# Moving two taps per block from ScalarE and GpSimd to VectorE in the last pair of a depthwise convolution

### What is the reference?

```python
def conformer_conv_mixer(h, w_in, w_dw, b_dw, ln_g, ln_b, w_out):
    u = h @ w_in                                  # (2048, 1024) @ (1024, 6144)
    a, b, gate = jnp.split(u, 3, axis=-1)
    v = a * jax.nn.sigmoid(b)
    v = causal_dwconv(v, w_dw) + b_dw             # 31 taps for each channel
    v = layernorm(v, ln_g, ln_b)
    return (jax.nn.silu(v) * jax.nn.silu(gate)) @ w_out

x = x + conformer_conv_mixer(rmsnorm(x, norm_g), ...)
return rmsnorm(x, final_g)
```

### Which lines change?

In the last of the eight pairs ScalarE makes 12 products per block instead of 14, and VectorE does 19 taps instead of 17. GpSimd's additions follow from the products: 12 instead of 14 for the pair's two blocks, each block's last one the fold.

```diff
-ACT_TAPS = (14,) * 8
+ACT_TAPS = (14,) * 7 + (12,)
 DVE_TAPS = tuple(TAPS - taps for taps in ACT_TAPS)
 ADDS = tuple(taps // 2 for taps in ACT_TAPS)
```

### Where does the old version spend its time?

The page is one execution under the profiler, slowest core; times in us unless marked ns, Lnnn a source line. Parts: engine busy times, 40 slices in busy tenths (PEclk is TensorE's granted clock), DMA queues, the critical chain, the costliest instruction groups (busy, mean ns, idle before and its releaser), DMA issues.

```text
span 247.9 us, 3844 instructions; the slowest of 8 cores (245.9 to 247.9 us)
## 1 busy us (share of the span) xinstructions
PE 222.7 (90%) x1234; PEld 195.6 (79%) x1234; DVE 200.6 (81%) x436; ACT 189.3 (76%) x370; POOL 161.9 (65%) x146
## 2 busy tenths in 40 slices
PE   6699899998999999999999999499199889999990
PEld 6478788987989899899899897388069768888770
DVE  0238704999998998999999999999966999988453
ACT  2207999969889999999999996898956686775221
POOL 0430169984999999999999999999967500000000
PEclk9979999999999999999999999999959999999996
DMA  6999989969959979989988793325305599100022
GB/s 116 299 323 351 306 169 261 301 160 214 274 128 254 217 201 231 220 220 219 202 237 188 170 315 81 120 85 146 108 1 188 190 254 334 56 0 1 3 85 85
DMA packets 13269, 45.30 MB, mean 183 GB/s; under 512 B 1600, under 2 KB 1856, under 8 KB 13248
## 3 DMA queue, kind: packets, MB, share of 16 engines
q1 hardware_dynamic: 11232, 37.71, 50.2%
q0 software_dynamic: 2016, 7.34, 16.9%
HBM read 44.00 MB, written 1.05 MB: 182 GB/s over the span
## 4 chain that ended last, share of the span: by engine, by line
PE 29%; POOL 27%; issue 23%; ACT 8%; DVE 7%; DMA 3%; SPq 1%; DVEq 0%; POOLq 0%; ACTq 0%
POOL pacc L853 22%; PE u L1000 12%; PE u L948 8%; PE u L938 6%; POOL pacc L857 4%; DMA x_sb<-xT_dram 3%; ACT prod L541 3%; ACT w_hi L496 2%; POOL w_lo L841 2%; DVE h L729 1%; DVE h_lo L735 1%; DVE w_lo L630 1%; PE bc_ps L971 1%; DVE y_lo L787 1%; DVE conv L780 1%
## 5 line engine op out<-in xcount | busy, mean ns | idle before, releaser
L853 POOL TENSOR_TENSOR pacc<-pacc,prod 128x512 f32<-128x512 f32 x96 | 124.7, 1471 | 3.9 <-ACT prod L541 2.7
L695 DVE SCALAR_TENSOR_TENSOR acc<-v,wdw,acc 128x256 f32<-128x256 f32 x256 | 103.7, 482 | 0.0
L541 ACT ACTIVATE prod<-v,wdw 128x256 f32<-128x256 f32 x192 | 82.6, 501 | 7.5 <-POOL pacc L853 7.2
L938 PE MATMUL u<-h,w_raw 128*128 128x256 f32 (+1 forms) x320 | 74.8, 391 | 3.8 <-ACT sig L511 3.4
L938 PEld LDWEIGHTS u<-h,w_raw 128*128 128x128 f32 x320 | 60.1, 190 | 15.5 <-ACT sig L511 3.8
L948 PE MATMUL u<-h_hi,w_hi 128*128 128x286 f32 (+1 forms) x208 | 62.7, 302 | 1.0 <-DVE w_lo L630 1.0
L948 PE MATMUL u<-h_hi,w_lo 128*128 128x286 f32 (+1 forms) x208 | 60.8, 293 | 0.0
L948 PE MATMUL u<-h_lo,w_hi 128*128 128x286 f32 (+1 forms) x208 | 60.7, 292 | 0.0
L496 ACT ACTIVATE w_hi<-w_raw 128x1024 fp32r<-128x1024 f32 x42 | 43.3, 1049 | 1.0 <-PE u L948 0.6
L948 PEld LDWEIGHTS u<-h_hi,w_hi 128*128 128x128 f32 x208 | 39.3, 189 | 2.0 <-DVE w_lo L630 1.5
L948 PEld LDWEIGHTS u<-h_lo,w_hi 128*128 128x128 f32 x208 | 39.1, 188 | 0.5
(11 more groups left out here) (81 smaller groups left out, 219.7 us busy)
## 6 DMA issues: line engine op xcount, KB each, us to landing
w_raw<-w_in_dram SPq DMA_DIRECT2D x48, 512.0 KB, 8.1
w_raw<-w_out_dram SPq DMA_DIRECT2D x16, 512.0 KB, 4.0
w_lo<-w_in_dram POOLq DMA_DIRECT2D x14, 512.0 KB, 7.8
x_sb<-xT_dram SPq DMA_DIRECT2D x4, 288.0 KB, 7.6
rows<-x_rows_dram SPq DMA_DIRECT2D x2, 512.0 KB, 9.0
out_dram<-rows SPq DMA_DIRECT2D x4, 256.0 KB, 2.1
fin_g<-final_g_dram SPq DMA_DIRECT2D x1, 512.0 KB, 7.6
wdw<-w_dw_dram SPq DMA_DIRECT2D x1, 248.0 KB, 9.2
```

Source lines behind the costliest of these rows:

```text
L541: nc.scalar.activation(dst, tap(c, k), ACT.Copy, scale=weight(c, k)).then_inc(prod_ready, 1)
L695: nc.vector.scalar_tensor_tensor(out=a, in0=tap(c, k), scalar=weight(c, k), in1=a, op0=ALU.mult, op1=ALU.add)\
L853: nc.gpsimd.tensor_tensor(total, total, part(prod, fill % PROD, 2 * TOK), ALU.add)\
L938: last = nc.tensor.matmul(to, w_raw[:, at:at + P], hk(h if i >= HEAD_GATES else xg, k, lo), start=k == 0, stop=k == KD - 1)
```

### How fast was the old version?

| what | before |
|---|---|
| median of 3 runs | 249.58 us (248.84 to 255.84) |
| profiled execution | 249.67 us, span 247.9 us on its slowest core |
| TensorE busy | 222.7 us (90%) |
| VectorE busy | 200.6 us (81%) |
| ScalarE busy | 189.3 us (76%) |
| GpSimd busy | 161.9 us (65%) |
| GpSimd's additions, L853 | 96, 1471 ns each |
| VectorE's taps, L695 | 256, 482 ns each |
| ScalarE's products, L541 | 192, 501 ns each |
| chain that ended last | PE 29%, POOL 27% (pacc L853 alone 22%), issue 23%, ACT 8%, DVE 7% |

### Faster or slower?

The kernel now needs 1.1% more time.

The changed kernel took 252.31 us in the median (251.78 to 255.55) against 249.58 us, a ratio of 1.0109 with a 95% interval of 1.0087 to 1.0132: slower by 1.1%. The profiled execution took 251.85 us, with a span of 250.1 us on its slowest core, core 4.

The account below looks back on a forecast made before the run. GpSimd ended last before; after, VectorE's totals behind the added taps were to hold TensorE's sums: 1.04 us plus up to 0.5 us of clock, +1.0 to +1.5 us on 249.4 us, giving 250.6 us, range 249.2 to 251.9 us.

Parts of the forecast that it names:

- GpSimd ends about 2.5 us sooner and VectorE's gap is filled: Last pair: two additions fewer end GpSimd's folds near 179.1 us; four taps, 1.58 us, fill VectorE's 1.57 us idle.
- The totals behind the taps set TensorE's start: Last pair: VectorE's last total follows the added taps, TensorE's two matmuls wait for it, and pair 7's sums follow them.
- Size of this delay, 1.04 us: TensorE's sums of pair 7 start at 183.14 us, when the totals' matmuls end, instead of 182.10 us: 1.04 us later.
- Up to 0.5 us more for the clock: Half clock after TensorE resumes lasts correspondingly later, so the sums' last part and next projection lose up to 0.5 us.
- the end moves with them: After pair 7's sums, mean, variance and output matmuls form one chain without slack, so the end moves: +1.0 to +1.5 us.
- The rest of the kernel as before: Outside the last pair no term was added; the sum was put on 249.4 us, the middle of three undisturbed times.
- the forecast mechanism: Last pair: totals moved 1.58 us behind VectorE's added taps delay TensorE's sums and the end, +1.0 to +1.5 us.

Follow-up runs that it names:

- first load: The changed kernel as first measured against the kernel before: 252.31 us against 249.58 us in the median, ratio 1.0109.
- third load: The changed kernel loaded again without an edit, beside the kernel before: 256.43 us against 256.12 us, ratio 1.000; no core at full clock.

### Why the prediction missed, and by which step

The main cause of the measured 2.7 us is not in the last pair but in the head of the program, which the change leaves as it is. On the slowest core of the profiled execution 1.57 us of the 2.17 us between the spans arose ahead of 32 us: TensorE's granted clock was at half for 6.8 us there in the changed kernel and for 3.4 us in the kernel before, and VectorE's first gated unit (its product `v` of the first block) came at 31.64 us in place of 30.07 us. TensorE worked without a gap over the stretch that made the difference, 9.45 us in place of 7.80 us for the same matmuls. Only 0.60 us came from the first gated unit to the end, and 0.35 us in the mean of 20 and 18 cores whose mean granted clock was above 0.945 ("at full clock").

Point by point, with times counted from VectorE's last gated unit, just ahead of the last pair's taps:

- *GpSimd ends about 2.5 us sooner and VectorE's gap is filled*: right. VectorE's last tap ended 20.09 us after the last gated unit in place of 18.53 us, 1.56 us later (forecast 1.58 us), its idle 1.6 us ahead of the merges was gone, and GpSimd's folds were done before it.
- *The totals behind the taps set TensorE's start*: right, and shown by an experiment. TensorE's sums over the last pair started 22.94 us after the last gated unit in place of 22.14 us. With the totals of squares put eight taps ahead of the end, and nothing else changed, they started after 21.67 us.
- *Size of this delay, 1.04 us*: it measured 0.80 us. The forecast took the end of TensorE's two matmuls over the totals for the time at which the next could start, 2.05 us after their own start; back to back, the next one started 1.84 us after it, because neighbouring matmuls overlap (on the slowest core the totals' rows end at 184.68 us and the next begins at 184.47 us).
- *Up to 0.5 us more for the clock*: wrong in sign. The sums took 3.2 us in the mean in place of 3.7 us, since less of them lay at half clock: the clock came back 2.7 us after their start in place of 4.3 us (means of 20 and 18 cores). Of the 0.80 us only 0.3 us were left at the end (88.17 us from the last gated unit to the end in place of 87.88 us, means of 20 and 18 cores), so "the end moves with them" is the step that was mis-sized: 0.3 us in place of 1.0 to 1.5 us.
- *The rest of the kernel as before*: the step that put the time outside the range. The sum was put on 249.4 us, the mean of three executions of the kernel before (248.84, 249.58 and 249.67 us), and left no room for the head. In 154 spans of the unchanged kernel's cores at full clock 14 took 248.5 us or more, up to 250.1 us, around a mean of 247.06 us, and its eight executions below 252 us took 248.83 to 251.30 us, so the time of the slowest of eight cores moves by 2 us without any change. On its 14 profiled cores at full clock the first gated unit came at 28.7 to 30.2 us, a spread of 1.5 us, and the rest took 216.8 to 217.9 us, a spread of 1.1 us. A range of 249.2 to 251.9 us was too narrow for that.

That the kernel came out slower, as forecast, is mostly luck: the forecast mechanism is worth 0.3 us at the end, and on the slowest core the head brought 1.57 us.

Three things speak for the head's fall being no fixed part of the changed program. With four matmuls put into TensorE's waits in the head of both kernels, the cores at full clock took 247.15 us changed and 246.97 us unchanged (means of 40 and 45 cores), 0.18 us apart, and none took more than 248.4 us; but one unchanged core at a mean clock of 0.945 took 251.6 us, and with the totals moved as well 3 of 22 cores took 248.7 to 250.1 us. In the changed kernel's first load its core 4 took 250.0 to 250.5 us in three executions and 245.9 and 246.2 us in two others, and a profiled execution of its third load had no long head on any of eight cores: the first gated unit came at 28.5 to 29.8 us. And the unchanged kernel had cores at 249.5 to 250.1 us and a mean clock of 0.951 or 0.952 too, which points to a long head there, though none of these was profiled.

The Trainium skill, page "TensorE: Matmul & The Clock Gate", section "Part 1: The HAM clock gate", says that the throttled state is the default and that activity releases it. The trace agrees as to the release: on the slowest core of the changed kernel the clock fell to half at 13.8 us, and under work without a gap it came back at 20.6 us. Ahead of the fall TensorE was busy for 0.53 to 0.90 of each microsecond from 8 to 14 us while it waited for pieces of `x`.

How long the clock stayed at half went with where its fall lay to the sums of squares of `x` (TensorE's sums toward the first norm, inside the first chunk), in both kernels alike. In the six long falls that the profiles show, these sums ended 0.9 to 3.8 us after the fall; in eleven of the twelve short ones, of 3.4 us, they were over by 0.7 us after it, and the twelfth fall came some 3 us ahead of them. Why the long ones fell so early against these sums, no run shows.

What stays open: whether the change has a part in how often the long head comes. The profiles show half clock for 6.8 us in the head on 6 of 24 cores of the changed kernel, in two of three executions, and on none of 16 cores of the unchanged one; and 5 of 54 cores of the changed kernel at full clock, all in its first load, took 249.4 us or more, against 5 of 154 of the unchanged one. The runs show that the changed program does not need the long head, not that it is as rare there as in the unchanged one.

### What carries over to other kernels?

Taking work from the engine that ends last moves the end only as far as the next one waiting: look for what is ordered behind the work you add, here a total that another engine needs first. Read the instructions' starts from a fixed event near the change, on every core, before the time of the slowest core is put down to the change; here that told 0.80 us to within 0.03 us, while the time of the slowest core moved by 2 us for another reason. Where a kernel runs on all cores, compare the heads of the slowest cores first.

### What did the runs show of the hardware?

On the slowest core of either kernel TensorE's clock fell to half in the head after waits for `x`; it stayed there for 3.4 us before and for 6.8 us after, though TensorE was then busy without a gap on both. On one core of the changed kernel with filling matmuls it was 10.2 us (12.7 to 22.9 us), also under work without a gap.

VectorE's subtraction of 128x1024 numbers took 3.03 us beside GpSimd's subtraction of the same size before, and 1.22 us after, when GpSimd had ended its own (at 183.0 us); it cost nothing, since TensorE was not waiting for it. The first line is before, the second after:

```profile
181.96 3.03 DVE L630 TENSOR_TENSOR w_lo<-w_raw,w_hi 128x1024 fp32r<-128x1024 f32 x1
```

```profile
183.19 1.22 DVE L630 TENSOR_TENSOR w_lo<-w_raw,w_hi 128x1024 fp32r<-128x1024 f32 x1
```
